# A decoder step on eight cores: keeping the cached keys and values from the chip's memory, and another order of the projections

## The chip, the cores and the metric

The kernel runs on the 8 NeuronCores of one Trainium2 chip, every core with the same program and its own data. The metric is the time of one execution on the device in microseconds, that of the slowest core; given is the median of several runs. A core has the engines TensorE (PE), VectorE (DVE), ScalarE (ACT), GpSimd (POOL) and SyncE (SP), and 16 DMA engines. SP and POOL issue all DMAs here: SP the weights, POOL the rest.

## The reference

One layer of a decoder, for 256 prompt tokens and for 8 sequences of 8 new tokens that read caches of past keys and values. Cut to what matters here:

```python
for l in range(DEPTH):                                   # DEPTH = 1, D_MODEL = 2048
    qa, ka, va, qb, kb, vb, ga, gb = project_inputs(hs, pos_s, w_in[l])   # rope on q and k
    buf_a = jnp.concatenate([cache_a_kv[l], jnp.stack([ka, va], 2)], 1)
    o_a, _ = gathered_window_attn(qa, buf_a, 1, a_sinks[l])
    a_s.append(buf_a[:, buf_a.shape[1] - min(A_WINDOW, PAST_LEN + T):])
    for g, (win, dil) in enumerate(B_PATTERNS):          # (128, 1), (512, 4), (2048, 16)
        buf = jnp.concatenate([b_caches[g][l], jnp.stack([kb[:, :, g], vb[:, :, g]], 2)], 1)
        o, lse = gathered_window_attn(qb[:, :, g, :, None, :], buf, dil)
        b_s[g].append(buf[:, buf.shape[1] - min(win, PAST_LEN + T):])
    o_b = combine_dilations(outs, lses)
    hs = finish_layer(hs, o_a, o_b, ga, gb, *rest)
```

`finish_layer` is gate, output product, layer norm, a feed-forward block with squared ReLU of width 8192 and a second layer norm, all in float32. The outputs are the layer's result and, for each cache, the rows still in the window followed by the new ones: `a_s` and `b_s`. Most of their rows are rows of the input caches. Of the third group (dilation 16, 1024 past rows) the new tokens can reach only the rows whose position modulo 16 is 0 to 7.

## The kernel before

Each core owns 32 prompt tokens (every eighth) and one sequence of 8 new tokens, 40 rows. All weights are read by every core: 235 chunks of 1 MB (128 x 2048 float32), in the order of `CHUNKS`, which follows `GROUPS`: the projections `PROJ` (20 groups), the branch products, the output product, the feed-forward. SP loads chunk c into `raw[:, c % 10]`, a ring of 10 buffers, and waits before it for `chunk_done`, which PE raises at the end of chunk c-10 (lines 257 to 263). PE works the chunks in order, and the program of each engine is one loop over c in which helpers are called at fixed chunks, by tables such as `ROTATE_AT`, `SCORES_AT`, `EXP_AT`.

- The projections: Q (5 groups of 4 chunks), KA (2 chunks, keys and values of mixer A), K and V (3 groups of 4 each), G (8 groups of 4, the gates). KA, K0 and V0 are needed for all 256 tokens, so their chunks are wide (`WIDE`, 10 of them): beside the 8 products for the own rows (`product`, line 834) PE does 48 products for the other 224 tokens (`wide`, lines 859, 860 and 865) with the weights split by ACT into a high part (line 507) and by DVE into a low part (line 753). K1 and V1 take 32 more tokens (`paired`, lines 845 and 846).
- After a group, ACT copies the upper half of its accumulator (`shift_low`, 340) and DVE adds it (`fold`, 583) three chunks behind. `rotate` (598 to 615) on DVE applies rope, `turn` (909) on PE transposes the result one chunk later and `turn_out` on ACT copies it out four chunks later. `ROTATE_AT` gives the chunk of each of the 14 jobs. A projection that reuses PSUM banks waits for the work that reads them (lines 877 to 885).
- The order is `PROJ`: Q0 KA K0 Q1 G0 V0 Q2 G1 K1 Q3 Q4 V1 K2 V2 G2 ... G7. From the last chunk of V2 (T0, chunk 53) on, the six attention units run two chunks apart, SA and SB for the new tokens. SB reads `kvc`: first the transposed keys of the three caches, `kT_b` (9 blocks of 128 rows, 512 wide, 2.36 MB), loaded after V1 (line 293), then in the same buffer the values, `v_b`, loaded after the scores (line 314). The third cache is there with its reachable rows only. `kvc` lies in the same bytes as `mT`, `xn` and `r`, which later parts write.
- The kept rows go out as four copies from DRAM to DRAM on POOL's queue (line 290): `keep_b3` (4 MB) at the start of K0, `keep_a` and `keep_b1` at the start of Q1, `keep_b2` (2 MB) at the start of V0.

Of the kernel before, what the change touches and what calls it, by code (L numbers as in the profile page):

```python
# [19 lines left out]
ACT = mybir.ActivationFunctionType  # L20
# [4 lines left out]
P = 128  # L25
# [19 lines left out]
EPS = 1e-5  # L45


PROJ = [("Q", 0), ("KA", 0), ("K", 0), ("Q", 1), ("G", 0), ("V", 0), ("Q", 2), ("G", 1), ("K", 1), ("Q", 3), ("Q", 4), ("V", 1),
        ("K", 2), ("V", 2)] + [("G", g) for g in range(2, 8)]
BRANCH = [(k, n) for n in range(4) for k in ("BA", "BB")]  # L50
OUT = [("O", n) for n in range(4)]
FEED = [("F1", 0)] + [g for f in range(1, NF) for g in (("F1", f), ("F2", f - 1))] + [("F2", NF - 1)]
# [3 lines left out]
for group in GROUPS:  # L56
# [19 lines left out]


ROTATE_AT = {
    FIRST[("K", 0)] + 1: (("Q", 0), "own"), FIRST[("K", 0)] + 2: (("KA", 0), "own"),
    FIRST[("K", 0)] + 3: (("KA", 0), "A"), FIRST[("K", 0)] + 4: (("KA", 0), "B"),  # L80
    FIRST[("V", 0)] + 1: (("K", 0), "own"), FIRST[("V", 0)] + 2: (("K", 0), "A"),
    FIRST[("V", 0)] + 3: (("K", 0), "B"), FIRST[("V", 0)] + 4: (("Q", 1), "own"),
    FIRST[("K", 1)] + 1: (("Q", 2), "own"), FIRST[("V", 1)] + 1: (("K", 1), "own"), FIRST[("V", 1)] + 2: (("K", 1), "A"),
    FIRST[("V", 1)] + 3: (("Q", 3), "own"), FIRST[("V", 1)] + 4: (("Q", 4), "own"),
    LAST[("K", 2)] + 3: (("K", 2), "own"),
}
JOBS = [ROTATE_AT[c] for c in sorted(ROTATE_AT)]
SLOT = {job: c for c, job in ROTATE_AT.items()}
# [2 lines left out]
OTHERS = (("KA", 0), ("K", 0), ("V", 0), ("K", 1), ("V", 1))  # L91
ROPED = {("KA", 0): "B", ("K", 0): "B", ("K", 1): "A"}
COPIED = (("V", 0), ("V", 1))


UNITS = ["A0", "A1", "SA", "B0", "B1", "SB"]
# [25 lines left out]
def program(nc, a, o):  # L122
    ctx = ExitStack()
    with ctx:
# [3 lines left out]
        def sem(name):  # L128
            return ctx.enter_context(nc.semaphore(name))

        def overlay(*sets):
# [68 lines left out]
        probsT, probsT_out, values, o_out = (sem(n) for n in ("probsT", "probsT_out", "values", "o_out"))  # L200
        sigmoided, br_lo, br_sum, gated, m_turned, m_out = (
            sem(n) for n in ("sigmoided", "br_lo", "br_sum", "gated", "m_turned", "m_out"))
        x_in, rows_in, res_sum, stats, aggregated, rooted, rstd = (
            sem(n) for n in ("x_in", "rows_in", "res_sum", "stats", "aggregated", "rooted", "rstd"))
        z_done, z_turned, h_scaled, h_ready, resid = (
# [27 lines left out]

        def half_of(half):
            return slice(1024 * half, 1024 * half + 1024)

        def stage(half):
            return raw[:, RAW - 2 + half, 0:16 * NX].rearrange("p (k n) -> p k n", k=8)
# [31 lines left out]
        @block.gpsimd  # L270
        def _(pool):

            pool.memset(nat[:], 0.0).then_inc(zeroed, 1)
            pool.memset(kn[:], 0.0).then_inc(zeroed, 1)
            pool.memset(vns[:], 0.0).then_inc(zeroed, 1)
            pool.memset(QaS[:], 0.0).then_inc(zeroed, 1)
            pool.memset(Qblk[:], 0.0).then_inc(zeroed, 1)
            pool.memset(eps[:], EPS).then_inc(zeroed, 1)
            pool.memset(gates[:], 0.0).then_inc(zeroed, 1)
            for dst, name in ((ident, "ident"), (rope, "rope"), (sel, "sel"), (eye_alpha, "eye_alpha"), (mask_a, "mask_a"), (mask_p, "mask_p"),  # L280
                              (mask_sa, "mask_sa"), (sink_a, "sink_a"), (sink_sa, "sink_sa"), (vecs, "vecs")):
                pool.dma_start(dst[:], a[name]).then_inc(const_in, 16)
            pool.dma_start(kca[:, 0:P], a["kT_a"]).then_inc(vca_in, 16)
            pool.dma_start(vca[:], a["v_a"]).then_inc(vca_in, 16)


            for name, at in (("b3", ("K", 0)), ("a", ("Q", 1)), ("b1", ("Q", 1)), ("b2", ("V", 0))):
                pool.wait_ge(chunk_done, FIRST[at])
                past, keep = a["cache_" + name].shape[0], o["keep_" + name].shape[0]
                pool.dma_start(o["keep_" + name], a["cache_" + name][past - keep:past]).then_inc(kept, 16)  # L290

            pool.wait_ge(chunk_done, LAST[("V", 1)] + 1)
            pool.dma_start(kvc[:], a["kT_b"]).then_inc(kc_in, 16)
            pool.dma_start(mask_sb[0:64], a["mask_sb"]).then_inc(mask_in, 16)

            pool.wait_ge(zeroed, NZERO)
            pool.wait_ge(turned_out, JOB[("Q", 4), "own"] + 1)
            for kv in range(KVA):
                for par in range(2):
                    dst = QaS[64 * kv:64 * kv + 64, 64 * kv:64 * kv + 64].rearrange("p (t w i) -> p t w i", t=4, w=2)[:, :, par]  # L300
                    pool.tensor_copy(dst, qTs[64 * par:64 * par + 64, 4 * kv:4 * kv + 4])
            for g in range(NG):
                for par in range(2):
                    for t in range(4):
                        col = 16 * t + DT * par
                        last = pool.tensor_copy(Qblk[64 * par:64 * par + 64, g, t, col:col + DT], qTs[64 * par:64 * par + 64, 8 + 4 * g + t])
            last.then_inc(staged, 1)

            pool.wait_ge(roped, JOB[("K", 2), "own"] + 1)
            pool.dma_start(o["k_new"], knat[0:NO]).then_inc(k_stored, 16)  # L310
            pool.wait_ge(folded, ORDER[("V", 2)] + 1)
            pool.dma_start(o["v_new"], vnat[0:NO]).then_inc(v_stored, 16)
            pool.wait_ge(scores, NU)
            pool.dma_start(kvc[:], a["v_b"]).then_inc(vc_in, 16)

            pool.wait_ge(values, NU)
            pool.wait_ge(k_stored, 16)
            pool.wait_ge(v_stored, 16)
            pool.dma_start(xn[0:NO], a["x_nat"]).then_inc(x_in, 16)
            pool.wait_ge(chunk_done, LAST[BRANCH[-1]] + 1)  # L320
            for dst, k in ((g2, 0), (b2, 1)):
                pool.dma_start(dst[0:NO], a["rows"][k:k + 1].broadcast_to([NO, D])).then_inc(rows_in, 16)

            pool.wait_ge(kept, 64)


        @block.scalar
        def _(act):
# [32 lines left out]
            def turn_out(j):  # L361
# [16 lines left out]
                else:  # L378
# [4 lines left out]
                                (1, "A"): (B2_PAR, NP_), (2, "own"): (B3_OWN, NP_)}[n, blk]  # L383
                    last = act.activation(kTb[:, :, col:col + wid], ps[:, :, 0:wid], ACT.Copy)
                last.then_inc(turned_out, 1)

            def exps(u):
                act.wait_ge(shifted, u + 1)
# [75 lines left out]

            def mix_out(n):
                act.wait_ge(m_turned, n + 1)
                act.activation(mT[:, 4 * n:4 * n + 4], bank[6 + n % 2][:, 0:4 * NO].rearrange("p (t n) -> p t n", t=4),
                               ACT.Copy).then_inc(m_out, 1)

# [41 lines left out]
            for c in range(NC):  # L511
# [11 lines left out]
                        place_values(group)  # L523
                if c - TURNED in ROTATE_AT:
                    turn_out(JOB[ROTATE_AT[c - TURNED]])
                if c in EXP_AT:
                    exps(EXP_AT[c])
                if c in PT_AT:
# [32 lines left out]
        def _(dve):  # L561
# [56 lines left out]
            def front(u):  # L618
# [9 lines left out]
                if unit in ("A0", "A1"):  # L628
                    nh, n = 2, SEQ
                    last = dve.scalar_tensor_tensor(S[:, 0:2 * SEQ].rearrange("p (h k) -> p h k", h=2), psum[:, 1:3, 0:SEQ],  # L630
                                                    SCALE, mask_a[:, :].rearrange("p (h k) -> p h k", h=1).broadcast_to([P, 2, SEQ]), ALU.mult, ALU.add)
                elif unit in ("B0", "B1"):
                    n = NB_KEYS
                    last = dve.scalar_tensor_tensor(S[:, 0:n], ps[:, 0:n], SCALE, mask_p[:], ALU.mult, ALU.add)
                elif unit == "SA":
                    n = P + DT
                    last = dve.scalar_tensor_tensor(S[:, 0:n], ps[:, 0:n], SCALE, mask_sa[:], ALU.mult, ALU.add)
                else:
                    dve.wait_ge(mask_in, 16)
                    rows, n = 64, SB_KEYS  # L640
                    for k, lo, hi in ((4, 0, SB_2), (1, SB_2, SB_3), (2, SB_3, SB_KEYS)):
                        last = dve.scalar_tensor_tensor(S[0:rows, lo:hi], bank[k][0:rows, 0:hi - lo], SCALE, mask_sb[0:rows, lo:hi], ALU.mult, ALU.add)
# [46 lines left out]
            def whole_rows(n, src, first):  # L689

                part = r[0:NO, W * n:W * n + W]
                dve.wait_ge(lo_copied, first + n + 1)
                dve.tensor_tensor(part, src[0:NO], tmp_lo[0:NO, n % 2], ALU.add).then_inc(folded, 1)
                dve.wait_ge(folded, first + n + 1)
                dve.bn_stats(bst[0:NO, n], part).then_inc(stats, 1)
# [120 lines left out]
        def _(pe):  # L816
# [81 lines left out]
            def turn(j):  # L898
# [10 lines left out]
                    mm = pe.transpose(bank[6 + j % 2][:, rows * t:rows * t + rows], src[:, P * t:P * t + P], ident[0:rows, 0:rows])  # L909
                mm.then_inc(turned, 1)  # L910

            def unit_scores(u):
                unit, ps = UNITS[u], bank[1 + u % 2]
                if u == 0:
                    pe.wait_ge(turned_out, JOB[("Q", 1), "own"] + 1)
                    pe.wait_ge(roped, NJOB)
                    pe.wait_ge(others_copied, len(COPIED))
# [172 lines left out]
            for c, (group, k) in enumerate(CHUNKS):  # L1090
                run.get(group[0], projection)(group, c, k)
                if c - TURN in ROTATE_AT:
                    turn(JOB[ROTATE_AT[c - TURN]])
                if c in SCORES_AT:
                    unit_scores(SCORES_AT[c])
                if c in TURN_AT:
# [140 lines left out]
```

## Time and profile before

| | us |
|---|---|
| median of 3 runs | 820.96 |
| lowest and highest | 819.38, 826.07 |
| profiled execution, its time | 821.65 |
| profiled execution, span of the slowest core (2) | 819.9 |
| spans of the 8 cores | 813.8 to 819.9 |

The page shows one execution on the slowest core; the span is from its first to its last instruction. In the page's 40 slices (20.5 us each) a digit is a busy share in tenths, and GB/s is what the core's 16 DMA engines moved, a copied byte counted once. The rows that the prediction rests on stand below.

### The profile page before, as it was taken

How to read it: one execution, taken by the hardware profiler on the slowest of the kernel's cores; microseconds unless marked ns; L12 is line 12 of the kernel's file. 1: busy time of each engine (PE TensorE's matmuls, PEld its weight loads, DVE VectorE, ACT ScalarE, POOL GpSimd, SP SyncE). 2: the span in 40 equal slices, each digit the busy share in tenths (PEclk: the TensorE clock that was granted, in tenths of full speed). 3: DMA queues.
4: the chain of work that ended last, by engine and by line, in shares of the span. 5: the costliest groups of instructions: out<-in, count | busy, mean ns of one | idle time of the engine just before them, and what ended most of it. 6: DMA issues, size and time to landing. Idle time of an engine off the chain costs nothing.

```text
span 819.9 us, 6544 instructions; the slowest of 8 cores (813.8 to 819.9 us)
## 1 busy us (share of the span) xinstructions
PE 623.2 (76%) x2764; PEld 227.1 (28%) x2764; DVE 117.2 (14%) x214; ACT 88.1 (11%) x159; POOL 21.6 (3%) x63
## 2 busy tenths in 40 slices
PE   3689989988688998667678887787756676666674
PEld 0366445322123432122133332222212122112121
DVE  0324235113113200221030000000000000000004
ACT  0323113100112231111000000000000000000000
POOL 5000000000200000000000000000000000000000
PEclk9589999999789999999978888888899999999998
DMA  8999999999999999999999999999999999999991
GB/s 264 344 323 172 272 239 333 338 336 345 330 339 339 349 337 338 333 311 339 341 345 341 331 341 348 335 340 341 338 342 337 340 343 345 337 331 342 345 329 40
DMA packets 35845, 262.59 MB, mean 320 GB/s; under 512 B 4304, under 2 KB 4336, under 8 KB 5504
## 3 DMA queue, kind: packets, MB, share of 16 engines
q1 hardware_dynamic: 34472, 247.87, 89.8%
q0 software_dynamic: 1344, 14.30, 7.2%
q8 instruction: 22, 0.36, 0.2%
q14 instruction: 7, 0.06, 0.0%
HBM read 261.30 MB, written 7.73 MB: 328 GB/s over the span
## 4 chain that ended last, share of the span: by engine, by line
DMA 76%; PE 20%; DVE 2%; ACT 1%; SPq 0%; issue 0%; DVEq 0%; ACTq 0%
DMA s_raw<-in_w_dram 73%; PE psum L834 12%; DMA s_raw<-in_x_oth_dram 3%; PE psum L859 2%; PE psum L860 2%; PE psum L865 2%; ACT s_whi L507 0%; PE psum L845 0%; DVE s_xn L812 0%; SPq L263 0%; DVE s_r L808 0%; DVE s_wlo L753 0%; PE psum L909 0%; PE psum L1062 0%; ACT s_xoh L498 0%
## 5 line engine op out<-in xcount | busy, mean ns | idle before, releaser
L834 PE MATMUL psum<-s_raw,s_actT 128*40 128x512 f32 (+2 forms) x1088 | 281.6, 646 | 106.3 <-DMA s_raw<-in_w_dram 96.1
L834 PE MATMUL psum<-s_raw,s_uT 128*64 128x512 f32 (+1 forms) x512 | 133.4, 640 | 45.2 <-DMA s_raw<-in_w_dram 45.0
L834 PEld LDWEIGHTS psum<-s_raw,s_actT 128*40 128x40 f32 (+1 forms) x1088 | 76.2, 134 | 281.6 <-issue 143.5
L834 PEld LDWEIGHTS psum<-s_raw,s_uT 128*64 128x64 f32 (+1 forms) x512 | 32.8, 131 | 129.4 <-issue 128.3
L736 DVE TENSOR_TENSOR s_scratch<-psum,s_vecs 128x160 f32<-128x160 f32 x16 | 5.2, 325 | 361.5 <-PE psum L1079 361.5
L486 ACT ACTIVATE s_ue<-psum 104x512 f32<-104x512 f32 x16 | 9.6, 597 | 363.1 <-PE psum L834 363.1
L834 PE MATMUL psum<-s_raw,s_mT 128*40 128x512 f32 x128 | 31.8, 621 | 15.6 <-DMA s_raw<-in_w_dram 15.6
L859 PE MATMUL psum<-s_whi,s_xol 128*112 128x512 f32 (+1 forms) x96 | 36.7, 390 | 2.5 <-ACT s_whi L507 2.5
L860 PE MATMUL psum<-s_whi,s_xoh 128*112 128x512 f32 (+1 forms) x96 | 35.4, 377 | 0.0
L834 PE MATMUL psum<-s_raw,s_oT 128*40 128x512 f32 x96 | 23.0, 598 | 11.5 <-DMA s_raw<-in_w_dram 10.3
L753 DVE TENSOR_TENSOR s_wlo<-s_raw,s_whi 128x2048 fp32r<-128x2048 f32 x10 | 22.9, 2292 | 51.7 <-ACT s_whi L507 51.7
L845 PE MATMUL psum<-s_raw,s_xp 128*64 128x512 f32 x64 | 28.3, 594 | 1.5 <-DVE s_nat L583 1.4
L846 PE MATMUL psum<-s_raw,s_actT 128*40 128x512 f32 x64 | 28.2, 594 | 0.0
L507 ACT ACTIVATE s_whi<-s_raw 128x2048 fp32r<-128x2048 f32 x10 | 19.1, 1914 | 61.3 <-PE psum L860 43.2
L859 PEld LDWEIGHTS psum<-s_whi,s_xol 128*112 128x112 f32 x96 | 18.7, 195 | 15.1 <-issue 7.6
L1079 PEld LDWEIGHTS psum<-s_sel,s_ue 104*128 104x128 f32 x128 | 16.7, 204 | 13.7 <-issue 13.7
L865 PE MATMUL psum<-s_wlo,s_xoh 128*112 128x512 f32 (+1 forms) x96 | 20.3, 357 | 0.0
L860 PEld LDWEIGHTS psum<-s_whi,s_xoh 128*112 128x112 f32 x96 | 18.7, 195 | 3.3
L1079 PE MATMUL psum<-s_sel,s_ue 104*128 104x40 f32 x128 | 18.6, 297 | 0.0
L340 ACT ACTIVATE s_tmp_lo<-psum 40x512 f32<-40x512 f32 (+1 forms) x16 | 9.3, 578 | 82.2 <-PE psum L834 61.2
L834 PEld LDWEIGHTS psum<-s_raw,s_mT 128*40 128x40 f32 x128 | 7.3, 118 | 37.5 <-issue 24.8
L865 PEld LDWEIGHTS psum<-s_wlo,s_xoh 128*112 128x112 f32 x96 | 15.1, 174 | 3.7
(192 smaller groups left out, 292.5 us busy)
## 6 DMA issues: line engine op xcount, KB each, us to landing
s_raw<-in_w_dram SPq DMA_DIRECT2D x233, 1024.0 KB, 28.9
s_kvc<-in_kT_b_dram POOLq DMA_DIRECT2D x1, 2304.0 KB, 15.2
s_kvc<-in_v_b_dram POOLq DMA_DIRECT2D x1, 2304.0 KB, 15.6
out_keep_b_dram<-in_cache_b_dram POOLq DMA_DIRECT2D x1, 2016.0 KB, 18.8
s_raw<-in_x_oth_dram SPq DMA_DIRECT2D x2, 896.0 KB, 24.9
s_raw<-in_w_dram SPq DMA_DIRECT2D x2, 512.0 KB, 25.9
out_keep_b_dram<-in_cache_b_dram POOLq DMA_DIRECT2D x1, 480.0 KB, 10.8
s_xs<-in_x_own_dram SPq DMA_DIRECT2D x1, 320.0 KB, 3.4
```

What stands on the lines that cost most here:

```text
L340: act.activation(tmp_lo[0:NO, i % 2, 0:width], src[LO:M, 0:width], ACT.Copy).then_inc(lo_copied, 1)
L486: act.activation(ue[0:M, f % 2], bank[acc_bank(("F1", f))][0:M], ACT.Copy).then_inc(u_out, 1)
L507: act.activation(whi[:], raw[:, c % RAW], ACT.Copy).then_inc(hi_done, 1)
L736: dve.tensor_tensor(tmp, bank[2 + f % 2][:, 0:4 * NO].rearrange("p (t n) -> p t n", t=4), vec, ALU.add).then_inc(u_biased, 1)
L753: dve.tensor_tensor(wlo[:], raw[:, c % RAW], whi[:].bitcast(F32), ALU.subtract).then_inc(lo_done, 1)
L834: mm = pe.matmul(out[low:low + x.shape[-1], 0:cols], x, w[:, t], start=first and t < 2, stop=last and t >= tiles - 2)
L845: pe.matmul(other[0:LO], xp[:, kt + t], w[:, t], **flags)
L846: mm = pe.matmul(out[LO:M], actT[:, kt + t, 0:NO], w[:, t], **flags)
L859: pe.matmul(out, xol[:, kt + t, some], hi[:, t], start=first and t == 0, stop=False)
L860: mm = pe.matmul(out, xoh[:, kt + t, some], hi[:, t], start=False, stop=False)
L865: mm = pe.matmul(out, xoh[:, kt + t, some], lo[:, t], start=False, stop=last and t == tiles - 1)
L1079: mm = pe.matmul(bank[2 + f % 2][:, NO * t:NO * t + NO], ue[0:M, f % 2, P * t:P * t + P], sel[0:M], start=True, stop=True)
```

## The change

Four things change.

1. The order of the projections is Q0 KA Q1 K0 G0 Q2 G1 V0 Q3 Q4 K1 K2 V1 V2, then the gates G2 to G7, and `ROTATE_AT` is written out anew for it.
2. Of the copies from DRAM to DRAM two stay: `keep_a`, and of `keep_b3` the rows 8 to 15 of each 16 (2 MB). Both are issued at the start of K0.
3. `kT_b` is loaded after V0 instead of after V1. From chunk LAST[V0] + 8 (37) on, at every second chunk, PE turns one block of 128 keys back (4 transposes into bank 2 or 5, `turn_keys`), ACT copies it to one of four places in `s_sb` and `mask_sb` (`copy_keys`) and POOL stores it to its kept rows (`keep_rows`), nine times. `mask_sb` is loaded only when these stores have landed.
4. When `v_b` has landed, POOL stores its nine blocks to their kept rows. `x_nat`, ACT's first copy into `mT` and DVE's first write of `r` wait for these stores.

```diff
-PROJ = [("Q", 0), ("KA", 0), ("K", 0), ("Q", 1), ("G", 0), ("V", 0), ("Q", 2), ("G", 1), ("K", 1), ("Q", 3), ("Q", 4), ("V", 1),
-        ("K", 2), ("V", 2)] + [("G", g) for g in range(2, 8)]
+PROJ = [("Q", 0), ("KA", 0), ("Q", 1), ("K", 0), ("G", 0), ("Q", 2), ("G", 1), ("V", 0), ("Q", 3), ("Q", 4), ("K", 1), ("K", 2),
+        ("V", 1), ("V", 2)] + [("G", g) for g in range(2, 8)]
 ROTATE_AT = {
...
+    FIRST[("Q", 1)] + 1: (("Q", 0), "own"), FIRST[("Q", 1)] + 2: (("KA", 0), "own"),
+    FIRST[("Q", 1)] + 3: (("KA", 0), "A"), FIRST[("Q", 1)] + 4: (("KA", 0), "B"), FIRST[("K", 0)] + 3: (("Q", 1), "own"),
+    FIRST[("G", 0)] + 3: (("K", 0), "own"), FIRST[("Q", 2)]: (("K", 0), "A"),
+    FIRST[("Q", 2)] + 1: (("K", 0), "B"), FIRST[("G", 1)] + 3: (("Q", 2), "own"),
+    FIRST[("Q", 4)] + 3: (("Q", 3), "own"), FIRST[("K", 1)] + 3: (("Q", 4), "own"),
+    FIRST[("K", 2)] + 3: (("K", 1), "own"), FIRST[("V", 1)]: (("K", 1), "A"), FIRST[("V", 1)] + 3: (("K", 2), "own"),
 }
+NKEY = 9
+KEYS_AT = {LAST[("V", 0)] + 8 + 2 * b: b for b in range(NKEY)}
...
+        def key_rows(b):
+            return (s_sb, mask_sb)[b // 2 % 2][:, W * (b % 2):W * (b % 2) + W]
+
+        def keep_rows(b, cols):
+            if b == 0:
+                return 8, o["keep_b1"][:, cols]
+            if b < 5:
+                skip = 8 if b == 1 else 0
+                return skip, o["keep_b2"][P * (b - 1) + skip - 8:P * b - 8, cols]
+            return 0, o["keep_b3"].rearrange("(b a i) c -> b a i c", b=4, i=16)[b - 5, :, 0:8, cols]
...
-            for name, at in (("b3", ("K", 0)), ("a", ("Q", 1)), ("b1", ("Q", 1)), ("b2", ("V", 0))):
-                pool.wait_ge(chunk_done, FIRST[at])
-                past, keep = a["cache_" + name].shape[0], o["keep_" + name].shape[0]
-                pool.dma_start(o["keep_" + name], a["cache_" + name][past - keep:past]).then_inc(kept, 16)
-
-            pool.wait_ge(chunk_done, LAST[("V", 1)] + 1)
+            pool.wait_ge(chunk_done, FIRST[("K", 0)])
+            far = lambda t: t.rearrange("(a i) c -> a i c", i=16)[:, 8:16]
+            pool.dma_start(far(o["keep_b3"]), far(a["cache_b3"])).then_inc(far_kept, 16)
+            pool.dma_start(o["keep_a"], a["cache_a"][DT:P]).then_inc(kept, 16)
+
+            pool.wait_ge(chunk_done, LAST[("V", 0)] + 1)
             pool.dma_start(kvc[:], a["kT_b"]).then_inc(kc_in, 16)
+            for b in range(NKEY):
+                pool.wait_ge(keys_copied, b + 1)
+                skip, dst = keep_rows(b, slice(0, W))
+                pool.dma_start(dst, key_rows(b)[skip:P]).then_inc(keys_kept[b % 4], 16)
+            for k in range(4):
+                pool.wait_ge(keys_kept[k], 16 * len(range(k, NKEY, 4)))
             pool.dma_start(mask_sb[0:64], a["mask_sb"]).then_inc(mask_in, 16)
...
             pool.dma_start(kvc[:], a["v_b"]).then_inc(vc_in, 16)
+            pool.wait_ge(vc_in, 16)
+            for b in range(NKEY):
+                skip, dst = keep_rows(b, slice(W, 2 * W))
+                pool.dma_start(dst, vc[skip:P, b]).then_inc(values_kept, 16)
 
             pool.wait_ge(values, NU)
+            pool.wait_ge(values_kept, 16 * NKEY)
...
+            def copy_keys(b):
+                act.wait_ge(keys_turned, b + 1)
+                if b >= 4:
+                    act.wait_ge(keys_kept[b % 4], 16 * (b // 4))
+                act.activation(key_rows(b), bank[(2, 5)[b % 2]][:], ACT.Copy).then_inc(keys_copied, 1)
...
             def mix_out(n):
                 act.wait_ge(m_turned, n + 1)
+                if n == 0:
+                    act.wait_ge(values_kept, 16 * NKEY)
...
+            def turn_keys(b):
+
+                if b == 0:
+                    pe.wait_ge(kc_in, 16)
+                    pe.wait_ge(others_copied, 1)
+                    pe.wait_ge(roped, JOB[("K", 0), "B"] + 1)
+                    pe.wait_ge(const_in, 16 * NCONST)
+                if b >= 2:
+                    pe.wait_ge(keys_copied, b - 1)
+                for t in range(4):
+                    mm = pe.transpose(bank[(2, 5)[b % 2]][:, P * t:P * t + P], kc[:, t, P * b:P * b + P], ident[:])
+                mm.then_inc(keys_turned, 1)
+
             def unit_scores(u):
                 unit, ps = UNITS[u], bank[1 + u % 2]
                 if u == 0:
+                    pe.wait_ge(keys_copied, NKEY)
```

Left out: the new semaphores, the calls of `turn_keys` at c in `KEYS_AT` and of `copy_keys` one chunk later, DVE's waits for the key stores ahead of SB's mask and for the value stores ahead of `r`, and the waits for the copies at POOL's end.

## Rows read from the trace of the kernel before

**Rows 1.** The page: 40 slices, HBM traffic, shares of the chain that ended last.
```profile
DMA  8999999999999999999999999999999999999991
GB/s 264 344 323 172 272 239 333 338 336 345 330 339 339 349 337 338 333 311 339 341 345 341 331 341 348 335 340 341 338 342 337 340 343 345 337 331 342 345 329 40
...
HBM read 261.30 MB, written 7.73 MB: 328 GB/s over the span
...
DMA 76%; PE 20%; DVE 2%; ACT 1%; SPq 0%; issue 0%; DVEq 0%; ACTq 0%
DMA s_raw<-in_w_dram 73%; PE psum L834 12%; DMA s_raw<-in_x_oth_dram 3%; PE psum L859 2%; PE psum L860 2%; PE psum L865 2%; ACT s_whi L507 0%; PE psum L845 0%; DVE s_xn L812 0%; SPq L263 0%; DVE s_r L808 0%; DVE s_wlo L753 0%; PE psum L909 0%; PE psum L1062 0%; ACT s_xoh L498 0%
```

**Rows 2.** Windows: stretch, PE, PEld, DVE, ACT, POOL busy, clock, DMA share, GB/s.
```profile
10.00:26.00 16.00, 10.21 (x30) 2.30 (x26) 0.00 (x0) 0.16 (x1) 1.65 (x4) 0.79 1.00 328
53.00:128.00 75.00, 67.87 (x279) 35.13 (x280) 26.07 (x36) 15.25 (x18) 1.92 (x4) 0.95 1.00 243
128.00:200.00 72.00, 64.73 (x298) 24.88 (x298) 21.54 (x39) 9.79 (x19) 0.00 (x0) 1.00 1.00 339
```

**Rows 3.** Timeline of POOL, whole span: start us, us, instruction, idle before.
```profile
5.07 0.71 POOL L282 DMA_DIRECT2D s_ident<-in_ident_dram  x1
...
11.07 0.58 POOL L284 DMA_DIRECT2D s_vca<-in_v_a_dram  x1
52.89 0.53 POOL L290 DMA_DIRECT2D out_keep_b_dram<-in_cache_b_dram  x1 [41.25 <-PE psum L865]
...
89.22 0.49 POOL L290 DMA_DIRECT2D out_keep_b_dram<-in_cache_b_dram  x1
104.13 0.50 POOL L290 DMA_DIRECT2D out_keep_b_dram<-in_cache_b_dram  x1 [14.42 <-PE psum L834]
...
279.61 0.57 POOL L314 DMA_DIRECT2D s_kvc<-in_v_b_dram  x1 [35.77 <-PE psum L945]
```

**Rows 4.** The line of the weight loads, L263: from issue to landing.
```profile
DMA to landing us min/median/max: 7.2/28.9/46.6
```

**Rows 5.** The chain that ended last, in order: start us, us, what.
```profile
70.94 1.87 PE psum L865 x8
...
78.56 1.87 PE psum L865 x8
80.43 0.37 PE psum L909 x4
...
267.05 34.78 DMA s_raw<-in_w_dram
...
303.85 30.09 DMA s_raw<-in_w_dram
```

**Rows 6.** Timeline of PE, three windows: start us, us, instructions, idle before.
```profile
50.52 2.07 PE L865 MATMUL psum<-s_wlo,s_xoh 128*112 128x256 f32 x16
55.83 3.60 PE L834 MATMUL psum<-s_raw,s_actT 128*64 128x512 f32 x8 [3.23 <-DVE s_nat L583]
...
93.00 10.83 PE L834 MATMUL psum<-s_raw,s_actT 128*64 128x512 f32 x48
...
264.31 0.83 PE L971 MATMUL psum<-s_ident,s_s 128*32 128x128 f32 x6
```

**Rows 7.** Timeline of DVE: rotations of KA, blocks A and B, first and last of 10.
```profile
82.81 0.28 DVE L598 TENSOR_TENSOR s_ra<-psum,s_rope 112x128 f32<-112x128 f32 x1
...
84.91 0.41 DVE L612 TENSOR_TENSOR s_rout<-s_ra,s_rb 112x256 f32<-112x256 f32 x1
```

**Rows 8.** The page's DMA issues: tensors, queue, count, KB, us to landing.
```profile
s_kvc<-in_kT_b_dram POOLq DMA_DIRECT2D x1, 2304.0 KB, 15.2
```

**Rows 9.** Timeline of ACT around the first copy into mT.
```profile
329.85 0.59 ACT L462 ACTIVATE s_tmp_lo<-psum 40x512 f32<-40x512 f32 x1 [6.31 <-PE psum L834]
...
343.40 0.30 ACT L467 ACTIVATE s_mT<-psum 128x160 f32<-128x160 f32 x1 [12.36 <-PE psum L1032]
```

More of the change, by code:

```diff
@@ L78 @@
 ROTATE_AT = {
[L79 to L85, printed above, removed]
+    FIRST[("Q", 1)] + 1: (("Q", 0), "own"), FIRST[("Q", 1)] + 2: (("KA", 0), "own"),
[4 more added lines that the diff above has]
+    FIRST[("K", 2)] + 3: (("K", 1), "own"), FIRST[("V", 1)]: (("K", 1), "A"), FIRST[("V", 1)] + 3: (("K", 2), "own"),
 }
@@ L202, in program @@
             sem(n) for n in ("sigmoided", "br_lo", "br_sum", "gated", "m_turned", "m_out"))
+        keys_turned, keys_copied, far_kept, values_kept = (sem(n) for n in ("keys_turned", "keys_copied", "far_kept", "values_kept"))
+        keys_kept = [sem(f"keys_kept{k}") for k in range(4)]
         x_in, rows_in, res_sum, stats, aggregated, rooted, rstd = (
@@ L322, in _ @@
                 pool.dma_start(dst[0:NO], a["rows"][k:k + 1].broadcast_to([NO, D])).then_inc(rows_in, 16)
-            pool.wait_ge(kept, 64)
+            pool.wait_ge(kept, 16)
+            pool.wait_ge(far_kept, 16)
         @block.scalar
@@ L525, in _ @@
                     turn_out(JOB[ROTATE_AT[c - TURNED]])
+                if c - 1 in KEYS_AT:
+                    copy_keys(KEYS_AT[c - 1])
                 if c in EXP_AT:
@@ L639, in front @@
                     dve.wait_ge(mask_in, 16)
+                    for k in range(4):
+                        dve.wait_ge(keys_kept[k], 16 * len(range(k, NKEY, 4)))
                     rows, n = 64, SB_KEYS
@@ L692, in whole_rows @@
                 dve.wait_ge(lo_copied, first + n + 1)
+                if n == 0:
+                    dve.wait_ge(values_kept, 16 * NKEY)
                 dve.tensor_tensor(part, src[0:NO], tmp_lo[0:NO, n % 2], ALU.add).then_inc(folded, 1)
@@ L1093, in _ @@
                     turn(JOB[ROTATE_AT[c - TURN]])
+                if c in KEYS_AT:
+                    turn_keys(KEYS_AT[c])
                 if c in SCORES_AT:
```

## The prediction

> **What bounds the kernel now.** I read the page first: the 40 slices, the queues, the chain. The DMA engines are busy in nine tenths or more of every slice but the first and last, and of the chain that ended last 76% is DMA, nearly all of it weight loads, against 20% of TensorE (PE) [rows 1]. The windows say how well that busy time is used. In 128:200 the core moves 339 GB/s, and the slices of the page stay near 340 from there on. In 53:128 the share is also 1.00, but only 243 GB/s are moved [rows 2]. Slices 4 to 6 of the page show the same hole (172, 272, 239) [rows 1]. So the stream of weights never pauses; it is slowed. GpSimd's timeline says by what: cache_b3 to keep_b3 is issued at 52.89, keep_b1, with keep_a just ahead of it, at 89.22, keep_b2 at 104.13 [rows 3], four copies from DRAM to DRAM. The reader is to see that the kernel ends about when the DMA engines have done all their work, so a change is priced in DMA time, plus any time in which the engines run out of requests.
>
> They can run out, since a load of chunk c waits until PE has finished chunk c-10. SyncE's line of weight loads shows how far they are from that: one lands 28.9 us after its issue in the median, and 7.2 at the least [rows 4], so it mostly stands behind nine others. In the chain, loads issued at 267.05 and 303.85 landed 34.78 and 30.09 us later [rows 5]. A stall of PE shorter than about 30 - 7 = 23 us there leaves the DMA engines with work and costs nothing. Where PE is the slow side (53 to 128, busy 67.87 of 75 us [rows 2]) the margin is smaller, and I work it out below.
>
> **The copies that go.** They carry 4,096 + 120 + 480 + 2,016 = 6,712 KB, 6.87 MB. In 53:128 75 us x 243 = 18.2 MB were moved, a copied byte counted once. The other 11.35 MB take 33.5 us at 339 GB/s, so the four copies took 75 - 33.5 = 41.5 us, 6.04 us per MB against 2.95 for weights. A copied byte costs about two loaded ones, which is what one expects if it is read and written. The HBM line agrees that both sides exist: 7.73 MB written [rows 1]. The term is -41.5.
>
> **The copies that stay.** keep_a (0.12 MB) and the rows 8 to 15 of each 16 of b3, 64 runs of 32 KB (2.10 MB): 2.22 MB x 6.04 = 13.4 us. Bounds: 6.6 if a copy cost only its bytes, and no dearer than 6.04 per MB, since the runs are still long. I take +13.4.
>
> **The new stores.** Nine key blocks and nine value blocks of 128 x 2 KB, two of each kind's rows shortened by 8: 4.65 MB from the chip's memory, in 2 KB pieces. No such store lies in the stream of before. At the price of weights (8 KB pieces) it is 4.65 x 2.95 = 13.7 us. The constants, pieces of 0.5 to 4.5 KB and some 0.87 MB, lowered 10:26 from 339 to 328 GB/s [rows 2]: 16 us x 11 = 0.18 MB lost over 0.87 MB, 20% dearer, 3.55 us per MB, 16.5 us. The far bound is the copies' 6.04, 28.1 us. The small reads are the nearest rows in piece size, the weights in being one-sided; I take 14.5, close to the one-sided price, since a store doesn't wait for a read of HBM. Key stores fall between chunks 37 and 54, value stores behind the load of v_b; neither has free DMA time under it, so all counts.
>
> The Trainium skill (DMA: Bandwidth & Descriptors, "Anatomy of one DMA") gives a DMA of this path about 2.0 us fixed plus its bytes at 436 GB/s: 2.6 us for each of 18 stores, an estimate of 47 us if the engines stood still meanwhile. This case's constants speak against the standing still: twelve small loads were issued at 5.07 to 11.07 us and 10:26 still moved 328 GB/s [rows 2, 3]. The fixed part is latency of one DMA beside others.
>
> **The new order.** The ten wide chunks (KA, K0, V0, with the split products for the other tokens) take PE longer than the DMA. One wide chunk is 7.62 us (70.94 to 78.56), a plain one 1.8 (48 products in 10.83 us are six chunks) [rows 5, 6], against 3.1 for a load (1.05 MB at 339). The old copies filled the DMA while PE worked on them; with half gone the ring must carry more. KA ends at 50.52 + 2.07 = 52.59 [rows 6]. Up to V0's end PE then has 16 plain chunks (Q1, G0, Q2, G1), 28.8 us, eight wide ones, 61.0, and eight sets of turning, about 0.37 each [rows 5], 3.0: it ends at 145.4. K0's first chunk must wait for the rotations of KA (its PSUM banks), which DVE does from 53 on, with K0's first split (2.3 us) between: the rotations of KA's blocks A and B took 82.81 to 85.32 [rows 7], its own rows half of that, so DVE is through by about 60, when Q1 ends. No stall there, but none to spare either. The stall of 3.23 us ahead of K0 (for DVE's fold of Q0 [rows 6], which the program puts behind the split of that chunk) should go, as Q1 now follows KA; if not, 148.6. When V0 ends, 30 chunks are done and the DMA may have loaded 39: 40.9 MB, with x 2.2, constants 0.9 and instructions 0.4 some 44.3 MB. By 53 it has, by the first three slices (264, 344 and 12 us of 323 [rows 1]), 16.3 MB; the other 28.0 at 339 take 82.6 us, to 135.6, and the remaining copies 13.4, to 149.0. With some 2 us from an issue to first data (of the 4.1 that the shortest landing has beyond a chunk's own 3.1 [rows 4]) the DMA is short by -1.6 to +1.6 us. As DVE's margin is thin too, I take +2. The same count at K0's end (14 chunks done, 23 allowed) leaves some 6 us of work. With the four chunks of G1 behind V0, PE would be through V0 7.2 us earlier, but with 4 x 3.1 = 12.4 us less allowed to the DMA, 5 us more of idling.
>
> The rotations move with the order: the same 14 jobs on DVE and ACT, PE's turning one chunk behind. No queue is passed but that of POOL, which now waits for V0's end, loads kT_b (15.2 us to landing [rows 8]) and then stands in nine waits for copied keys. PE asks for kT_b at chunk 37, 8 plain chunks after V0, 15 us: a stall of 0 to 2 us, covered by the ring.
>
> **PE, ACT and waits.** 36 transposes of 128x128: six of this kind took 0.83 us [rows 6], so 5 us. Nine ACT copies of 512 columns, 0.59 each [rows 9], 5.3 us. Both hidden under the stream: PE has 7 of 72 us free in 128:200 [rows 2], more with K0 and V0 gone from it. At the first scores PE waits for the ninth copy, 1 us. Behind the same point POOL waits for the last key store, then issues mask_sb and builds Qblk (5 us), and the third unit's scores need that: 2 to 3 us. On DVE mask, maximum and shift stand behind, on ACT the exponentials. Some 4 us against 23 of cover: 0. Without that cover they would cost their 4 us.
>
> Values: v_b, of the same size as kT_b, lands some 15.2 us after its issue [rows 8] and nine stores follow. If each 2 KB piece takes turns with one 8 KB weight piece, a store lasts 8 x (0.37 + 0.09) = 3.7 us by bytes, nine 33 us; with the issue at about 266 (279.61 less some 13 [rows 3]) they end at 317. The first who needs them is ACT's copy into mT, at 343.40 before [rows 9], about 333 then. It has 16 us to spare, and x_nat, which POOL loads behind them, is wanted first by the products of O, chunk 91 and on, 10 chunks later. So 0.
>
> **Sum.** -41.5 + 13.4 + 14.5 + 2 = -11.6 us. The profiled execution had a span of 819.9 and a time of 821.65, the median of the runs is 820.96, 0.7 lower. So the span goes to 808.3, and the median to 809.4; I say **809.5 us**.
>
> **Rivals.**
> 1. *The ring runs dry, the copies were nearly hidden.* PE is 90% busy in the same 75 us that I want to shorten. If wide chunks come later than I count (a stall between K0's rotations, the clock at its lower level, as at 55.83, where eight products took 3.60 us instead of 1.8 [rows 6]), each us of PE is one of DMA idle. At 8 us idle in place of 2 the time is 815.5; if all the gain went, 821. For it: the margin is 0 to 2. Against: the count is made of measured chunks, and PE is not waiting for data in that stretch, so its clock should stay granted. Chance 0.14.
> 2. *Stores as dear as pieces of 8 KB (slower).* If an engine spent on a 2 KB piece what it spends on 8 KB, 4.65 MB would cost 4 x 13.7 = 55 us and the time is 850. It decides from (41.5 - 13.4 - 2) / 4.65 = 5.6 us per MB, 1.9 times the price of weights; at the copies' 6.04 it is 823. Against: the constants at 3.55. Chance 0.07 for anything from 819 up.
> 3. *A fixed time for each store on the engines.* The shortest landing, 7.2, is 4.1 above a chunk's own 3.1 [rows 4]. Were that engine time, 18 stores would cost 74 us and the time be 883. Against: the weight loads have it too and still run at 339 GB/s. Chance 0.02. By the 2.0 us of the Trainium skill's page named above it would be 36 us, an estimate of 845.
> 4. *The value stores come late.* With two weight pieces to one of the store they last 9 x 6.7 = 60 us and end at 344. ACT stands in mT's copy for 11 us, with the branch shifts behind it and PE's BA3 behind those; 23 us of ring cover it: still 809.5, and only past some 12 us more does the end move. Chance 0.03 of a cost.
>
> **Chances and range.** The forecast, 804 to 814, has 0.74. With stores at 13.7 and no idling it is 806.6; with stores at 16.5 and 2.5 of idle 811.9; the copies' own price is uncertain by some 2. Taking in most of rival 1 the range is 804 to 818. A measurement of this kernel tells about 1% (8.2 us) from no change. Below 812.7: most of the forecast, 0.68. Within 1%: its upper end, most of rival 1, 0.24. Slower: 0.08.
>
> **What would show it.** In the profile after: the slices 4 to 6 back near 300 GB/s and a shallower dent where the keys and values are stored; the window from 53 to 148 at share 1.00 (idle under 3 us at V0's end); HBM read down by 4.65 MB and written the same; PE's first scores some 15 us earlier than before; no wait of ACT for values at mT. It is wrong if the DMA share falls well under 1 at 80 to 150 (rival 1), if the rate while storing drops under 250 GB/s (rivals 2, 3), or if PE waits at BA3 (rival 4).

## The result and the profile after

| | before | changed |
|---|---|---|
| median, us (5 runs each, side by side) | 824.39 | 814.84 |
| ratio of the runs, 95% interval | | 0.9891 (0.9868 to 0.9914) |
| profiled execution, its time and span | 821.65, 819.9 | 811.56, 809.8 |

The change makes the kernel 1.1% faster, 9.0 us (7.1 to 10.9), against 11.6 forecast. The median lies in the range of 804 to 818, and so does 812.0, which the ratio gives from the 820.96 that the forecast started from. One of the five runs of the changed kernel, 833.37 us, fell in a slower state of the chip, and the ratios here and below are of the other, fast runs alone. The page of the changed kernel (slowest core, 5), its slices, HBM traffic and some DMA issues (us to landing at the end):

```profile
PEclk9699999989979999999989999999999999999998
DMA  8999999999999999999999999999999999999991
GB/s 259 349 343 226 330 329 340 294 333 331 331 338 325 341 321 330 332 319 341 343 348 341 326 346 339 345 334 345 340 340 344 332 348 340 336 346 342 336 337 52
...
HBM read 256.65 MB, written 7.73 MB: 326 GB/s over the span
...
s_kvc<-in_kT_b_dram POOLq DMA_DIRECT2D x1, 2304.0 KB, 17.9
...
out_keep_b_dram<-s_kvc POOLq DMA_DIRECT2D x7, 256.0 KB, 18.5
```

The hole of slices 4 to 6 [rows 1] has shrunk to slice 4, and a small one is new in slice 8 (294). HBM reads are down by 4.65 MB, writes unchanged, and PE's first scores run at 219.1 instead of 239.4. kT_b takes 17.9 us to land, 15.2 before [rows 8], and a value store 18.5 in the median, as nine stand in one queue. The windows of the changed kernel, for the far copy, V0's end, the key stores, the stretch behind them, and the value stores (columns as in [rows 2]):

```profile
60.00:82.00 22.00, 19.81 (x85) 11.56 (x83) 5.18 (x3) 5.36 (x8) 1.01 (x2) 1.00 1.00 232
145.00:150.00 5.00, 5.00 (x24) 2.40 (x24) 0.68 (x1) 2.77 (x5) 0.56 (x1) 1.00 0.67 228
166.00:226.00 60.00, 59.16 (x279) 21.00 (x277) 12.70 (x26) 13.83 (x33) 4.94 (x9) 0.96 1.00 334
226.00:286.00 60.00, 45.95 (x292) 20.07 (x293) 13.51 (x40) 10.90 (x34) 6.31 (x32) 0.89 1.00 334
286.00:320.00 34.00, 29.97 (x148) 10.84 (x149) 2.44 (x4) 10.60 (x19) 5.37 (x10) 1.00 1.00 330
```

The DMA engines stand idle for a third of 5 us, 1.7 us, at V0's end and, behind the start of the kernel, for next to nothing elsewhere. On the other seven cores it is 0 to 2.4 us. In all the other stretches shown the share is 1.00, and what differs is the rate. PE stands still in two places that are new. The timeline of PE in the changed kernel, idle time ahead of an instruction in brackets:

```profile
165.35 1.11 PE L965 MATMUL psum<-s_ident,s_kvc 128*128 128x128 f32 x4 [4.32 <-DMA s_kvc<-in_kT_b_dram]
...
219.08 0.70 PE L983 MATMUL psum<-s_kTa,s_qTp 64*128 64x256 f32 x4 [0.69 <-ACT s_s_sb L420]
...
241.97 0.82 PE L994 MATMUL psum<-s_kca,s_QaS 128*128 128x136 f32 x2 [13.01 <-DVE s_s L669]
```

It waits 4.3 us for kT_b at the first key block, 0.7 at the first scores for the last copy, and 13.0 us for DVE at the third unit. DVE in turn waited for k_new, which POOL issues behind all else. The timelines of DVE and of POOL:

```profile
241.23 0.69 DVE L669 SCALAR_TENSOR_TENSOR s_s<-psum,s_mask_a 128x512 f32<-128x512 f32 x1 [18.94 <-DMA out_k_new_dram<-s_knat]
```
```profile
147.46 0.56 POOL L310 DMA_DIRECT2D s_kvc<-in_kT_b_dram  x1 [86.44 <-PE psum L908]
...
219.32 0.53 POOL L314 DMA_DIRECT2D out_keep_b_dram<-s_s_sb  x1 [3.63 <-ACT s_s_sb L420]
228.19 0.55 POOL L317 DMA_DIRECT2D s_mask_sb<-in_mask_sb_dram  x1 [8.35 <-DMA out_keep_b_dram<-s_s_sb]
...
229.77 3.58 POOL L329 COPY s_Qblk<-s_qTs 64x8 f32<-64x8 f32 x24
233.28 0.55 POOL L333 DMA_DIRECT2D out_k_new_dram<-s_knat  x1
...
286.05 4.83 POOL L341 DMA_DIRECT2D out_keep_b_dram<-s_kvc  x9 [14.99 <-DMA s_kvc<-in_v_b_dram]
315.86 0.54 POOL L347 DMA_DIRECT2D s_xn<-in_x_nat_dram  x1 [24.97 <-issue]
```

### The profile page after: what moved, and what is told of

It is laid out like the page before. It is cut to its first block, busy times and chain, and to the rows that moved or that the text cites. A ratio compares the mean times of both kernels' runs of the same rounds, so it can differ in the third digit from the quotient of the medians.

```text
span 809.8 us, 6656 instructions; the slowest of 8 cores (800.6 to 809.8 us)
## 1 busy us (share of the span) xinstructions
PE 605.4 (75%) x2800; PEld 228.0 (28%) x2800; DVE 117.4 (14%) x214; ACT 92.6 (11%) x168; POOL 30.3 (4%) x79
## 4 chain that ended last, share of the span: by engine, by line
DMA 61%; PE 33%; DVE 1%; issue 1%; ACT 1%; POOL 1%; SPq 0%; ACTq 0%; POOLq 0%; DVEq 0%
DMA s_raw<-in_w_dram 54%; PE psum L877 17%; DMA s_raw<-in_x_oth_dram 3%; PE psum L889 3%; PE psum L902 3%; PE psum L903 2%; DMA s_kvc<-in_kT_b_dram 2%; PE psum L908 2%; PE psum L1002 1%; DMA out_keep_b_dram<-s_mask_sb 1%; PE psum L1061 1%; DMA out_k_new_dram<-s_knat 1%; PE psum L952 1%; PE psum L965 1%; PE psum L888 1%
## 5 line engine op out<-in xcount | busy, mean ns | idle before, releaser
L877 PE MATMUL psum<-s_raw,s_actT 128*40 128x512 f32 (+2 forms) x1088 | 263.5, 612 | 81.8 <-DMA s_raw<-in_w_dram 75.3
L877 PE MATMUL psum<-s_raw,s_uT 128*40 128x512 f32 (+1 forms) x512 | 126.4, 609 | 57.3 <-DMA s_raw<-in_w_dram 55.7
L877 PEld LDWEIGHTS psum<-s_raw,s_uT 128*40 128x40 f32 (+1 forms) x512 | 32.3, 128 | 135.2 <-issue 131.9
L888 PE MATMUL psum<-s_raw,s_xp 128*64 128x512 f32 x64 | 31.2, 639 | 0.0
L889 PE MATMUL psum<-s_raw,s_actT 128*40 128x512 f32 x64 | 31.1, 637 | 0.0
L902 PEld LDWEIGHTS psum<-s_whi,s_xol 128*112 128x112 f32 x96 | 18.5, 193 | 13.4 <-issue 6.9
L903 PEld LDWEIGHTS psum<-s_whi,s_xoh 128*112 128x112 f32 x96 | 18.5, 193 | 3.2
L877 PEld LDWEIGHTS psum<-s_raw,s_oT 128*40 128x40 f32 x96 | 5.7, 121 | 29.2 <-issue 16.9
## 6 DMA issues: line engine op xcount, KB each, us to landing
s_kvc<-in_kT_b_dram POOLq DMA_DIRECT2D x1, 2304.0 KB, 17.9
out_keep_b_dram<-in_cache_b_dram POOLq DMA_DIRECT2D x1, 2048.0 KB, 19.5
out_keep_b_dram<-s_kvc POOLq DMA_DIRECT2D x7, 256.0 KB, 18.5
```

The lines of the kernel that those rows point to most:

```text
L877: mm = pe.matmul(out[low:low + x.shape[-1], 0:cols], x, w[:, t], start=first and t < 2, stop=last and t >= tiles - 2)
L888: pe.matmul(other[0:LO], xp[:, kt + t], w[:, t], **flags)
L889: mm = pe.matmul(out[LO:M], actT[:, kt + t, 0:NO], w[:, t], **flags)
L902: pe.matmul(out, xol[:, kt + t, some], hi[:, t], start=first and t == 0, stop=False)
L903: mm = pe.matmul(out, xoh[:, kt + t, some], hi[:, t], start=False, stop=False)
```

## The experiments

My theory behind the prediction: the kernel ends when the DMA engines have done their work, and PE matters only where the ring of 10 buffers lets them run dry, in the wide stretch up to V0's end. The rivals: a transfer costs its DMA time wherever it stands, so that the order does nothing; and PE's own stalls and additions are paid. Ratios are to the kernel before, with 95% intervals. The kernels are named e1 to e12. e1 to e4 ran on one chip, beside a kernel before of 821.45 us (median); e5 to e8 on a second chip, beside 832.63; e9 to e12 on a third, beside 832.96. So differences are taken between ratios. The changed kernel itself did not run beside e1 to e4; its ratio was 0.9891, 0.9912 and 0.9913 in the three sets that have it, and where e1 to e4 are set against it, it is against the 0.9891.

**Is the remaining copy free where it stands?** The far copy is that of rows 8 to 15 of each 16 of b3. The changed kernel without it (its rows are left unwritten, and the wait for it at POOL's end goes too), and with it moved:

```diff
-            pool.dma_start(far(o["keep_b3"]), far(a["cache_b3"])).then_inc(far_kept, 16)   # both
...
             pool.dma_start(o["v_new"], vnat[0:NO]).then_inc(v_stored, 16)
+            pool.dma_start(far(o["keep_b3"]), far(a["cache_b3"])).then_inc(far_kept, 16)   # e2 alone
```

> The changed kernel without the copy of the rows 8 to 15 of each 16 of b3, which are left unwritten; all else is as in the changed kernel. Theory (the ring is the limit at V0's end): the changed kernel's DMA engines were idle for only 1 to 3 us there, and PE's work up to there doesn't change, so without the copy's 11 to 13 us they idle 13 to 15 us instead, and the time stays that of the changed kernel, 0.985 to 0.993 of before. Rival (a copy costs its DMA time wherever it stands): 11 to 13 us less, 0.973 to 0.977 of before.

> The changed kernel with the same copy of 2 MB issued on GpSimd's queue after v_new, behind V2, instead of at the start of K0. Theory (the ring): the hole at V0's end is no longer filled (13 to 15 us of idle DMA engines before kT_b), and the copy costs 11 to 13 us later on: slower than the changed kernel by 10 to 13 us, 1.001 to 1.007 of before, with the same bytes and instructions. Rival (DMA time only): the time of the changed kernel, 0.989.

Without the copy (e1): 0.9875 (0.9848 to 0.9902), 1.3 us under the changed kernel, give or take 2.9: no measurable gain, and not the 11 to 13 us of the rival, though 2.1 MB are neither read nor written. Behind V2 (e2): 1.0038 (1.0018 to 1.0059), slower than the changed kernel by 0.0147, 12.1 us (9.6 to 14.6), with the same bytes. Set against e1, which ran beside it on the same chip, the late copy costs 0.0163, 13.4 us (10.6 to 16.2). Two windows of the kernel without the copy show where the time stays:

```profile
80.00:100.00 20.00, 20.00 (x90) 10.90 (x88) 9.18 (x16) 3.36 (x6) 0.00 (x0) 1.00 0.42 155
...
145.00:150.00 5.00, 5.00 (x23) 2.71 (x23) 0.68 (x1) 1.98 (x4) 0.56 (x1) 1.00 0.33 136
```

PE is busy without a pause, and the DMA engines idle 11.6 us in 80:100 and 3.4 in 145:150, 15 in all, as much as I had expected, but most of it already at K0's end. With the copy moved behind V2 the same two windows have shares of 0.50 and 0.30, 13.5 us, and the copy is then paid in full. So it is free, or nearly so, at K0, and its price elsewhere is 12.1 to 13.4 us for 2.1 MB, 5.8 to 6.4 us per MB. The 6.04 that I had worked out from [rows 2] lies between.

**What does each half of the change bring alone?** The changed kernel with the old `PROJ` and `ROTATE_AT`, and the kernel before with the new ones:

```diff
-PROJ = [("Q", 0), ("KA", 0), ("Q", 1), ("K", 0), ("G", 0), ("Q", 2), ("G", 1), ("V", 0), ...   # e3: new to old
+PROJ = [("Q", 0), ("KA", 0), ("K", 0), ("Q", 1), ("G", 0), ("V", 0), ("Q", 2), ("G", 1), ...   # e4: old to new
```

> The changed kernel with the old order of the projections and the old table of rotations: the keeping of keys and values from the chip alone. Theory (the ring): V0 ends at about 134 us, when the DMA may have loaded 31 chunks only; it has done them and the copies by 124, so it idles some 12 us where the changed kernel idles 2. Nearly the whole gain is gone: 0.996 to 1.004 of before. Rival (the order does nothing, PE is hidden): 0.989, as the changed kernel.

> The kernel before with the new order and the new table of rotations alone, with all four copies from DRAM to DRAM and kT_b loaded behind V1 as before. Theory: the DMA engines never idled in the kernel before (share 1.00 throughout) and all their bytes stay, so the order alone gains nothing: 0.997 to 1.003. Rival (the order is what gains, by keeping PE fed): about 0.99.

Keeping alone (e3): 1.0024 (1.0005 to 1.0043), the whole gain gone and a little more, 10.9 us (8.5 to 13.4) above the changed kernel. The order alone (e4): 0.9996 (0.998 to 1.0012), nothing. Only together do they gain. The windows of the keeping alone show the holes at K0's end and V0's:

```profile
85.00:90.00 5.00, 5.00 (x25) 3.19 (x25) 1.19 (x3) 1.14 (x4) 0.00 (x0) 1.00 0.27 115
125.00:140.00 15.00, 15.00 (x75) 8.20 (x75) 6.97 (x10) 6.23 (x12) 0.56 (x1) 1.00 0.42 155
```

The idle time is 3.7 + 8.7 = 12.4 us, against the 12 expected.

**Do PE's new stalls cost?** The changed kernel with POOL's queue in another order (e5): QaS and Qblk are built behind the fifth key store, k_new is issued behind the seventh.

```diff
                 pool.dma_start(dst, key_rows(b)[skip:P]).then_inc(keys_kept[b % 4], 16)
+                if b == 4:
+                    ...   # wait for Q4's turning, the copies into QaS and Qblk, staged
+                if b == 6:
+                    pool.wait_ge(roped, JOB[("K", 2), "own"] + 1)
+                    pool.dma_start(o["k_new"], knat[0:NO]).then_inc(k_stored, 16)
```

> The changed kernel with GpSimd's queue in another order: the building of QaS and Qblk stands behind the fifth key store and k_new behind the seventh, in place of behind the last one. In the changed kernel PE waited there from 229 to 242 us for k_new and Qblk. Theory (a ring of some 25 us covers it): PE's idle time between chunk 54 and 58 falls from 13 us to under 3, and the time is that of the changed kernel within 1 us, 0.987 to 0.991 of before. Rival (the wait costs): 3 to 10 us faster than the changed kernel.

And Q3 ahead of V0, which lets the DMA load four chunks more before V0 ends (e6); then both edits (e7); and the changed kernel itself beside them (e8):

```diff
-... ("Q", 2), ("G", 1), ("V", 0), ("Q", 3), ("Q", 4), ...     # PROJ
+... ("Q", 2), ("G", 1), ("Q", 3), ("V", 0), ("Q", 4), ...
...
-    FIRST[("Q", 4)] + 3: (("Q", 3), "own"), ...               # ROTATE_AT
+    FIRST[("V", 0)] + 3: (("Q", 3), "own"), ...
...
-KEYS_AT = {LAST[("V", 0)] + 8 + 2 * b: b for b in range(NKEY)}
+KEYS_AT = {LAST[("V", 0)] + 4 + 2 * b: b for b in range(NKEY)}
```

> The changed kernel with Q3 ahead of V0 (Q0 KA Q1 K0 G0 Q2 G1 Q3 V0 Q4 K1 K2 V1 V2), its rotation moved with it and the nine key blocks at the same chunks, 37 to 53. Theory (the ring): when V0 ends the DMA may have loaded 43 chunks and has some 7 us of work left, so its idle time of 1 to 3 us goes: faster than the changed kernel by 1 to 3 us, 0.984 to 0.988 of before. kT_b then comes some 12 us after PE wants it, which the ring covers. Rival (that stall isn't covered): slower than the changed kernel by up to 10 us.

> Both of these edits: Q3 ahead of V0, and GpSimd's queue in the other order. Theory: as with Q3 ahead alone, 0.984 to 0.988 of before, since the second edit saves only covered time. Rival: if two stalls of 12 and 13 us add up beyond the ring with Q3 ahead, this one is 2 to 5 us faster than Q3 ahead alone.

> The changed kernel unedited, on the same chip as the three others, as their measure: 0.987 to 0.991 of before.

The changed kernel again: 0.9912 (0.9893 to 0.993). With POOL's other order: 0.9894 (0.9873 to 0.9914), 1.5 us less, give or take 2.3. In its timeline PE's longest wait between 220 and 252 is 2.06 us, for weights; the wait for DVE at the third unit, 9.29 us in e8's profile and 13.01 in the first, is gone. So most of that time was covered; a cost of up to 3.8 us is not excluded. Q3 ahead: 0.9927 (0.9903 to 0.9952), both edits 0.9932 (0.9906 to 0.9957): no gain, and my expectation of 1 to 3 us faster was missed. A window of e8 says why:

```profile
145.00:150.00 5.00, 5.00 (x24) 2.78 (x24) 0.68 (x1) 1.86 (x4) 0.56 (x1) 1.00 1.01 315
```

Here the DMA is slower (334 GB/s from 345 to 600 us, where the first profile has 339) and PE is not (V0 ends within 1 us of where it did). The ring hardly runs dry at V0's end: from 80 to 160 us the DMA engines of the eight cores are idle for 0 to 1.0 us, so there is next to nothing to win. That it would win 1.7 us on the other chip wasn't tried. None of the three orders beats the changed kernel beyond the intervals.

**What do the stores cost?** The changed kernel without all 18 stores, without the nine key stores, without the key stores and the turning and copying of keys, and once more unedited. The rows of the stores left out stay unwritten, and the waits for these stores go with them; in e9 and e10 POOL waits for the nine copied keys instead, ahead of mask_sb:

```diff
-                pool.dma_start(dst, key_rows(b)[skip:P]).then_inc(keys_kept[b % 4], 16)   # e9, e10, e11
-                pool.dma_start(dst, vc[skip:P, b]).then_inc(values_kept, 16)              # e9
-                    turn_keys(KEYS_AT[c])                                                 # e11
-                    copy_keys(KEYS_AT[c - 1])                                             # e11
```

> The changed kernel without the 18 stores of key and value blocks (4.65 MB, left unwritten); keys are still turned and copied, and nothing waits for stores. Theory (stores cost DMA time after V0's end, where nothing idles): at 14.5 us as predicted for them the ratio to before is 0.971 to 0.974; at the dearer price of 3.6 us per MB, 16.8 us, which the lower rates of the profile while storing suggest (330 to 334 GB/s against 338 to 342), it is 0.968 to 0.971. Rival (they run beside the weights for little): above 0.98.

> The changed kernel without the nine key stores (2.33 MB) alone, keys still turned and copied. Half of the 18 stores: 7.2 us less at the predicted price (ratio 0.980 to 0.982), 8.4 us at the dearer one (0.978 to 0.981).

> The same, and without the 36 transposes on PE, the nine copies on ACT and PE's wait for kT_b at chunk 37. Theory (PE and ACT are hidden under the weight stream): the same time as with the transposes but no stores, within 1 us. Rival (PE's 5 us, and the 5 us it waits for kT_b, are paid): 5 to 10 us less.

> The changed kernel unedited, on the same chip as the three others, as their measure: 0.987 to 0.992 of before.

| | ratio (95% interval) | against e12, us |
|---|---|---|
| e12, changed | 0.9913 (0.9894 to 0.9933) | |
| e9, no stores | 0.9653 (0.9624 to 0.9682) | -21.7 |
| e10, no key stores | 0.9763 (0.9737 to 0.9788) | -12.5 |
| e11, no key stores, no turning | 0.9765 (0.9739 to 0.9792) | -12.3 |

The stores cost 0.0260 x 833 = 21.7 us, by the two intervals give or take 2.9, so 4.7 us per MB: above my 14.5, and above the 16.8 that I expected at most. The key stores, half of the bytes, cost 12.5 us (9.8 to 15.2), where I expected 7.2 to 8.4; the other half then costs 9.2, a difference that lies inside the intervals. Turning and copying the keys, PE's transposes and its wait for kT_b cost nothing measurable: e11 is 0.2 us above e10, give or take 3.1, and the rival wanted 5 to 10 us less. The windows of e12, then of e9, over the stretches of key stores, between, and of value stores:

```profile
165.00:225.00 60.00, 58.02 (x258) 20.18 (x256) 12.36 (x26) 11.38 (x29) 4.38 (x8) 0.89 1.00 316
225.00:285.00 60.00, 47.88 (x248) 19.38 (x246) 12.66 (x38) 9.95 (x29) 6.31 (x32) 0.76 1.00 327
285.00:345.00 60.00, 58.81 (x257) 20.75 (x253) 5.92 (x10) 14.31 (x31) 5.37 (x10) 0.81 1.00 321
```
```profile
165.00:225.00 60.00, 59.31 (x288) 21.62 (x286) 12.76 (x26) 13.82 (x33) 5.72 (x31) 0.98 1.00 334
225.00:285.00 60.00, 54.26 (x350) 24.33 (x349) 14.20 (x41) 16.29 (x43) 0.57 (x1) 0.94 1.00 334
285.00:345.00 60.00, 45.41 (x196) 14.08 (x194) 9.67 (x14) 9.65 (x19) 1.51 (x3) 1.00 1.00 327
```

With the stores 18, 7 and 6 GB/s less are moved, their own bytes counted in: 1.86 MB less over 180 us. With the 4.65 MB of the stores that is 6.5 MB of weights not loaded, 19.5 us at 334 GB/s, nearly all of the 21.7. The lower clock of the core shown for e12 (0.76 to 0.89) is not the reason: in the mean of the eight cores the rates are 323, 326 and 321 against 337, 334 and 329. The engines are busy all the time in both, so the cost is in the rate and not in a wait. A store is dearer per byte than a load, beside the stream.

The chip of the prediction has no run without stores, but its two profiles can be compared. In the slices 9 to 17, from 164 us on, the core moved 338 GB/s in the mean before [rows 1] and 331 after, 1.3 MB less in 184 us; with the stores' 4.65 MB that is 5.95 MB, 17.6 us at 338 GB/s. This count is rough: in e9 too, without any store, the rate is 7 GB/s lower in 285:345 than ahead of it.

## Why the prediction held, and where it didn't

- **The bound.** Right. In e1 2.1 MB less gain nothing measurable where the ring binds, in e2 they cost 12.1 us where it doesn't, and e11 against e10 shows PE's added work for the keys and its wait for kT_b hidden.
- **The copies that go and stay, -41.5 and +13.4.** The far copy's 12.1 to 13.4 us (e2) fits 13.4. e9 has none of the new stores and, over its cores, 0 to 2.4 us of idling, so little but these two terms stands between it and the kernel before: -41.5 + 12.1 = -29.4 us, and measured are 0.0347 x 833 = -28.9, give or take 2.4. The -41.5 by itself was not measured by taking the old copies out.
- **The new stores, +14.5.** This is the term that was sized wrong, and why the gain is 9.0 us and not 11.6. I took a price near that of weights, on the ground that a store doesn't wait for a read; measured are 21.7 (18.8 to 24.6) on another chip, half again my value, inside the outer bounds 13.7 and 28.1. On the chip of the prediction the rates give 17.6, and the sum closes with -41.5 + 12.1 + 2 and -9.0 measured at 18.4 us (17.1 if the far copy is put at 13.4); both are worked out, not measured by a run without stores. With 18.4 the same sum gives +2.5 us for e2 (13.5 of idling) and +1.4 for e3 (12.4); measured are +3.1 and +2.0. The 16.5 that the small constants gave was the nearer of my two readings, and I had set it aside on that ground, which no row had shown.
- **The new order, +2 us of idle.** Right: 1.7 us in the changed kernel's profile. The stall of 3.23 us ahead of K0 is gone. V0 ended at 147.2 us, though, where I had counted 145.4 without that stall. Put into my count, 147.2 gives 0.2 us of idling, and 1.7 were there, so that +2 came this close is partly luck. The same way of counting gave e3's 12 us. In e1 I expected the idle time at V0's end. The prediction's own count, 6 us of work left at K0's end with a copy of 13.4, would have put 7.4 us of it at K0's end; there were 11.6 (8.0 to 11.6 over the cores), so 2 to 5 us of work were left there and not 6.
- **PE, ACT and waits, 0.** Right in the sum, wrong in a part. I had the last key store, mask_sb and Qblk delaying the third unit by 2 to 3 us. I had missed that k_new stands behind them on POOL's queue and that DVE waits for it at the second unit: 13.0 us. The wait for kT_b was 4.3 us against 0 to 2. Neither cost anything measurable (e5, e11).
- **The values, 0.** Right that nothing waits for them. They were stored by 315.86, 317 forecast, but that nearness is luck. The forecast's own terms, issue at 266, 15.2 to landing and 33 for the stores, add up to 314; in the run v_b was issued at 270.5, landed in 15.6, and the stores took 29.8. The count of one store piece and one weight piece in turn was thus some 10% too long; and its 0.37 + 0.09 us per pair should be 0.39 + 0.10 at 339 GB/s, 35 us for nine stores. ACT's first copy into mT waited for PE, not for them:

```profile
334.51 0.30 ACT L504 ACTIVATE s_mT<-psum 128x160 f32<-128x160 f32 x1 [14.90 <-PE psum L1089]
```

- **The rivals.** The ring (1) is real: it takes all the gain in e3, but not with this order. Stores as dear as weight pieces of 8 KB (2) are excluded (55 us), dearer than loads is true. A fixed engine time for each store (3) of 4.1 us, 74 in all, is excluded too. By the Trainium skill (DMA: Bandwidth & Descriptors, "Anatomy of one DMA") I had an estimate of 47 us for 18 stores if the engines stood still for the fixed 2.0 us of each. The 21.7 us measured for all 18 say that they do not for most of it. Late values (4) did not come.

## What to carry to other kernels

Where a stream of loads through a ring of buffers sets the time, count at the end of each stretch in which compute is slower how many buffers the stream may have filled by then: as long as the stream has filled them all, bytes saved there gain nothing and a side transfer placed there is free, up to the time in which it would otherwise idle (here 12.1 us between two places for one copy, e2 against the changed kernel). Saving bytes and moving compute may each bring nothing alone and gain together (e3, e4). When a queue gets new blocking entries, list everything that already stood behind them, with its readers: here k_new, and a 13 us stall of PE that the ring hid.

## What the runs showed of the hardware that I had not expected

- A store from the chip's memory in rows of 2 KB cost 4.7 us per MB (4.0 to 5.3) beside a stream of loads (e9 against e12), 1.6 times a load's 3.0 (334 GB/s), and 4.2 by the rates in the windows; a DRAM to DRAM copy cost 5.8 to 6.4 (e2). On the chip of the prediction the rough count gives 3.8. Whether it is the piece size or the writing that costs is open; no run tells them apart.
- The same kernel before took 821.45 us on one chip and 832.63 and 832.96 on two others, 1.4% longer, and there the changed kernel's weights came at 334 instead of 339 GB/s. Its ratio was 0.9891, 0.9912 and 0.9913, within the intervals. The time for which the ring runs dry at V0's end differs from core to core more than from chip to chip: 0 to 2.4 us in the first profile, 0 to 1.0 in e8's, 0 to 2.2 in e12's.
